# A hybrid trunk step: the two one-strip expert items read gate and up weights by whole rows of 3584 columns

**Profile.** The page is one execution under the profiler, slowest core; times in us unless marked ns, Lnnn a source line. Parts: engine busy times, 40 slices in busy tenths (PEclk is TensorE's granted clock), DMA queues, the critical chain, the costliest instruction groups (busy, mean ns, idle before and its releaser), DMA issues.

```text
span 1706.9 us, 29318 instructions
## 1 busy us (share of the span) xinstructions
PE 1634.9 (96%) x12917; PEld 1045.6 (61%) x12917; DVE 710.5 (42%) x1071; ACT 560.5 (33%) x876; POOL 98.5 (6%) x110
## 2 busy tenths in 40 slices
PE   6999999999999999999899979999999998899998
PEld 4799988999999799998765323333333332333323
DVE  3577678544445677777886111101001002011112
ACT  3545545443334555555554111111011111111111
POOL 3120033000000020032000000000000000000000
PEclk9999999999999999999999989999999999999999
DMA  9564587877766644446788999999998999999996
GB/s 355 158 242 155 197 296 225 298 255 278 271 233 227 210 164 145 148 168 231 281 318 320 410 413 413 414 409 413 409 406 327 390 394 412 410 414 413 407 416 267
DMA packets 159455, 525.43 MB, mean 308 GB/s; under 512 B 5204, under 2 KB 11570, under 8 KB 152160
## 3 DMA queue, kind: packets, MB, share of 16 engines
q1 hardware_dynamic: 157088, 519.68, 79.5%
q0 software_dynamic: 2240, 3.88, 0.9%
HBM read 521.80 MB, written 1.74 MB: 307 GB/s over the span
## 4 chain that ended last, share of the span: by engine, by line
PE 78%; DVE 8%; DMA 8%; ACT 2%; SPq 2%; issue 2%; POOL 1%; ACTq 0%; DVEq 0%; POOLq 0%
PE ps L1924 12%; PE ps L1926 11%; PE ps L1925 11%; PE ps L2539 11%; PE ps L2449 9%; PE ps L2444 6%; DMA raw<-in_w_e_gate_dram 3%; PE ps L2460 2%; PE ps L2436 2%; PE ps L1930 2%; DVE wlo L1203 2%; SPq L612 2%; DMA e_raw<-in_w_e_gate_dram 2%; PE ps L2376 2%; PE ps L1994 2%
## 5 line engine op out<-in xcount | busy, mean ns | idle before, releaser
L1924 PE MATMUL ps<-acts_hi,whi 128*128 128x256 f32 x1600 | 460.2, 288 | 10.4 <-DVE wlo L1203 4.7
L1925 PE MATMUL ps<-acts_lo,whi 128*128 128x256 f32 x1600 | 452.5, 283 | 0.0
L1926 PE MATMUL ps<-acts_hi,wlo 128*128 128x256 f32 x1600 | 452.4, 283 | 0.0
L1203 DVE TENSOR_TENSOR wlo<-raw,whi 128x1024 fp32r<-128x1024 f32 (+1 forms) x220 | 266.9, 1254 | 170.0 <-ACT whi L747 169.7
L1924 PEld LDWEIGHTS ps<-acts_hi,whi 128*128 128x128 f32 x1600 | 306.5, 192 | 28.6 <-issue 20.9
L1925 PEld LDWEIGHTS ps<-acts_lo,whi 128*128 128x128 f32 x1600 | 306.6, 192 | 0.8 <-issue 0.7
L1926 PEld LDWEIGHTS ps<-acts_hi,wlo 128*128 128x128 f32 x1600 | 306.5, 192 | 0.0
L747 ACT ACTIVATE whi<-raw 128x1024 fp32r<-128x1024 f32 (+1 forms) x220 | 219.8, 1050 | 72.0 <-PE ps L1926 25.8
L2444 PE MATMUL ps<-e_raw,KTt 128*32 128x512 f32 x384 | 167.5, 592 | 1.1 <-DMA e_raw<-in_w_e_gate_dram 0.6
L2449 PE MATMUL ps<-e_raw,KTt 128*32 128x512 f32 x1104 | 161.2, 592 | 0.0
L2539 PE MATMUL ps<-e_raw,QT 128*32 128x512 f32 x1040 | 146.7, 599 | 0.0
(11 more groups left out here) (359 smaller groups left out, 2218.1 us busy)
## 6 DMA issues: line engine op xcount, KB each, us to landing
e_raw<-in_w_e_down_dram SPq DMA_DIRECT2D x38, 2048.0 KB, 19.0
e_raw<-in_w_e_gate_dram SPq DMA_DIRECT2D x36, 2048.0 KB, 16.5
e_raw<-in_w_e_up_dram SPq DMA_DIRECT2D x34, 2048.0 KB, 18.8
raw<-in_w_ada_dram SPq DMA_DIRECT2D x24, 2048.0 KB, 8.7
raw<-in_w_in_dram SPq DMA_DIRECT2D x22, 2048.0 KB, 8.2
raw<-in_w_e_up_dram SPq DMA_DIRECT2D x22, 2048.0 KB, 13.7
raw<-in_w_e_gate_dram SPq DMA_DIRECT2D x20, 2048.0 KB, 17.4
raw<-in_w_e_down_dram SPq DMA_DIRECT2D x18, 2048.0 KB, 16.4
```

What stands on the lines that cost most here:

```text
L1203: tt(w, part, h.bitcast(F32), ALU.subtract).then_inc(lo_piece, 1)
L1924: mm(out, a_hi, b_hi, start=start, stop=False, skip_group_check=shared)
L1925: mm(out, a_hi, b_lo, start=False, stop=False, skip_group_check=shared)
L1926: return mm(out, a_lo, b_hi, start=False, stop=stop, skip_group_check=shared)
```

**Timings so far.**

- median of 3 runs: 1713.93 us (1713.37 to 1716.54)
- the profiled execution: 1708.8 us
- its span: 1706.9 us
- TensorE (PE) busy: 1634.9 us, 96%
- VectorE (DVE) busy: 710.5 us, 42%
- ScalarE (ACT) busy: 560.5 us, 33%
- DMA, mean of the span: 308 GB/s, 525.43 MB

**Computes.**

```python
def swiglu(h, w_g, w_u, w_d):
    return (jax.nn.silu(h @ w_g) * (h @ w_u)) @ w_d

def moe_swiglu(h, w_router, w_g, w_u, w_d):
    t = h.reshape(-1, D_MODEL)                     # 256 tokens x 1024
    logits = (t @ w_router).astype(jnp.float32)
    top_v, top_i = lax.top_k(logits, TOP_K)        # 2 of 8
    top_w = jax.nn.softmax(top_v, axis=-1)
    gate = jnp.sum(jax.nn.one_hot(top_i, N_EXPERTS) * top_w[..., None], axis=1)
    out = jnp.zeros_like(t)
    for e in range(N_EXPERTS):                     # w_g, w_u: 1024 x 3584, w_d: 3584 x 1024, float32
        out = out + gate[:, e:e + 1] * swiglu(t, w_g[e], w_u[e], w_d[e])
    return out
```

**Change tried.** For a one-strip item the order of loads is now eight pairs (up row, gate row), one pair for each K tile, and then the seven down chunks: 23 transfers in place of 21. A row transfer brings one K tile of all 3584 columns (14336 bytes from each of 128 partitions, 1.75 MiB) and leaves 512 of a slot's 4096 columns unused. TensorE works off K tile by K tile and keeps all fourteen sums open until the last; only then do SiLU, the product, the turn and the seven down chunks follow. A slot of rows 0 to 6 is given back by a semaphore of its own.

```diff
+LONE_LOADS = [(_kind, _k) for _k in range(KT) for _kind in ("up_row", "gate_row")] + [("down", _c) for _c in range(CHUNKS)]
+ROWS_BACK = KT - 1
+
+def loads_of(i):
+    return LONE_LOADS if strips_of(i) == 1 else E_LOADS
...
-            j = E_LOADS.index((kind, ch))
+            j = loads_of(i).index((kind, ch))
+            if kind in ("up_row", "gate_row"):
+                return j, e_slot[e_place(j, i)][:, 0:DFF]
...
-                kind, ch = E_LOADS[j]
-                if isinstance(i, int) and i == 0 and kind != "down":
+                kind, ch = loads_of(i)[j]
+                if kind in ("up_row", "gate_row"):
+                    if ch < ROWS_BACK:
+                        sp.wait_ge(row_done, ROWS_BACK * lone_before(i) + ch + 1)
+                    else:
+                        sp.wait_ge(gate_done, i * CHUNKS)
+                        sp.wait_ge(up_done, i * CHUNKS)
+                elif isinstance(i, int) and i == 0 and kind != "down":
...
-                for j, (kind, ch) in enumerate(E_LOADS):
-                    if kind == "down":
+                for j, (kind, ch) in enumerate(loads_of(i)):
+                    if kind in ("up_row", "gate_row"):
+                        w = w_e_gate if kind == "gate_row" else w_e_up
+                        src = w[0, bass.ds(e, 1), :, :].rearrange("a (p k) n -> p (a k) n", p=P)[:, ch, :]
+                    elif kind == "down":
...
-                if S == 1:
-                    for k in range(depth):
-                        end = last and k == depth - 1
-                        for n in range(wide):
-                            for w, s, done in ((wg, 2 * n, gate_done), (wu, 2 * n + 1, up_done)):
-                                ins = mm(strip(lone_bank(ch), s), tokens(k0 + k, 0), cols(w, k, n),
-                                         start=first and k == 0, stop=end)
-                                if end:
-                                    ins.then_inc(done, 1)
...
+            def lone_row(k, i, u):
+
+                wu = landed("up_row", k, i, u)
+                wg = landed("gate_row", k, i, u)
+                for ch in range(CHUNKS):
+                    for w, s, done in ((wg, 2 * (ch % 2), gate_done), (wu, 2 * (ch % 2) + 1, up_done)):
+                        ins = mm(strip(lone_bank(ch), s), xe[:, k, 0:STRIP], w[:, 512 * ch:512 * ch + 512],
+                                 start=k == 0, stop=k == KT - 1)
+                        if k == KT - 1:
+                            ins.then_inc(done, 1)
+                        elif ch == CHUNKS - 1:
+                            if w is wu:
+                                ins.then_inc(row_done, 1)
+                            elif k in (1, 3, 5):
+                                ins.then_inc(step_done, 1)
...
+                if S == 1:
+                    for k in range(KT):
+                        lone_row(k, i, u)
+                        if k == 0:
+                            scatter(prior, strips_before(i), range(2), SCATTER_BANKS)
+                        if k == 1:
+                            pe.wait_ge(item_added, i * 4 - 2)
+                            scatter(prior, strips_before(i), range(2, 4), SCATTER_BANKS)
+                    turn_hidden(1, 0, i)
+                    for ch in range(CHUNKS - 1):
+                        down(1, ch, i, u)
+                    pe.wait_ge(selT_kept, i + 1)
+                    gather(i + 2, more, more)
+                    down(1, CHUNKS - 1, i, u)
+                    return
```

More of the change, by code:

```diff
@@ L135, with loads_since_first, lone_before @@
 LOADS = len(E_LOADS)
+LONE_LOADS = [(_kind, _k) for _k in range(KT) for _kind in ("up_row", "gate_row")] + [("down", _c) for _c in range(CHUNKS)]
+ROWS_BACK = KT - 1
+def loads_of(i):
+    return LONE_LOADS if strips_of(i) == 1 else E_LOADS
+def loads_since_first(i):
+    return sum(len(loads_of(m)) for m in range(1, i))
+def lone_before(i):
+    return sum(1 for n in ITEM_STRIPS[:i] if n == 1)
 def lone_bank(ch):
@@ L157, in e_place @@
         return j % FIRST_SLOTS
-    return E_RING[(LOADS * (i - 1) + j if isinstance(i, int) else LOADS * (FIXED - 1) + j % LOOP_SLOTS) % E_SLOTS]
+    return E_RING[(loads_since_first(i) + j if isinstance(i, int) else loads_since_first(FIXED) + j % LOOP_SLOTS) % E_SLOTS]
 def loads_before(place, j, i):
-    return [(jj, ii) for ii in range(i + 1) for jj in range(LOADS if ii < i else j) if e_place(jj, ii) == place]
+    return [(jj, ii) for ii in range(i + 1) for jj in range(len(loads_of(ii)) if ii < i else j) if e_place(jj, ii) == place]
 def split_part(m):
@@ L458, in build @@
          mask_done, pos_done, tab_done, staged, sel_done, selT_t, selT_kept, xe_t, xe_kept,
-         gate_done, up_done, part_done, up_parted, up_sum, e_hid, e_turn, e_kept, down_done, y_parted, y_first, y_kept, sc_fill,
+         gate_done, up_done, part_done, up_parted, up_sum, row_done, e_hid, e_turn, e_kept, down_done, y_parted, y_first, y_kept, sc_fill,
          res_turned, res_kept, sc_gated, pair_exp, item_added, out_ready, y_stored, lg_kept, lg_turned, gap_done, xe_split) = map(sem, (
@@ L462, in build @@
              "mask_done pos_done tab_done staged sel_done selT_t selT_kept xe_t xe_kept "
-             "gate_done up_done part_done up_parted up_sum e_hid e_turn e_kept down_done y_parted y_first y_kept sc_fill "
+             "gate_done up_done part_done up_parted up_sum row_done e_hid e_turn e_kept down_done y_parted y_first y_kept sc_fill "
              "res_turned res_kept sc_gated pair_exp item_added out_ready y_stored lg_kept lg_turned gap_done xe_split").split())
```

**Outcome.** The kernel needs nearly the same time, 0.44% more.

The changed kernel takes 1719.68 us (median of 13 runs, 1714.37 to 1724.76), the kernel before 1711.05 us in runs beside it (13 runs, 1709.24 to 1716.54). The ratio is 1.0044, with a 95% interval of 1.0032 to 1.0055: slower by 0.44%, or about 7.5 us (the two medians lie 8.6 us apart).

The account below looks back on a forecast made before the run. The prediction took TensorE to bound three-strip items and weight loads one-strip items. Some 4 us of delay in each of two one-strip items gave 1713.9 + 8 = 1722 us, range 1711 to 1731 us.

Parts of the forecast that it names:

- Transfers put off into the one-strip items: Items 1 and 5: eight row transfers, each 0.262 MB (0.64 us) short, put off up to 5 us into each item.
- queued transfers shelter: Starts of items 1 and 5: transfers still queued hide part of the delay, leaving some 4 us each, 8 us together.
- The delay is carried on: Behind item 1 three TensorE-bound items pass it on; behind item 5 the queue is full, with 3 us TensorE slack in item 7.
- Nothing of the removed waits lies on the path: Items 1 and 5: removing TensorE waits and down-chunk interleaving gains nothing, since the last weights' landing ends the item.
- Lower clock, 1 or 2 us: Seven down chunks behind the last row: begun at a lower clock, they may add 1 or 2 us.
- Longer runs "may give that back": Row transfers: longer runs of 14336 bytes may give back the 1 or 2 us of the down chunks' lower clock.
- The prediction's case for a faster kernel: Row loads: long runs 3% faster save 4 us on 59 MB; with smaller slots sheltered, 1709 us; chance 0.12 (over 0.2% faster).

**Why the prediction was right.**

The main cause of the loss is that a row of 3584 columns leaves an eighth of its slot empty, so that the ring of nine slots holds less when TensorE comes to a one-strip item, that is, to one of the two experts with few tokens (items 1 and 5). Inside these two items the changed kernel still had to load 34.3 and 34.7 MB. With the slots filled (seven transfers of 4096 columns in place of eight of 3584) it was 32.3 and 32.6 MB, and the kernel took 1710.41 us, against 1719.74 us for the changed kernel with one wait off the path taken away, timed beside it. That is 9.3 us (7.8 us by the means), about as much as the whole loss.

- **Transfers put off into the one-strip items.** The prediction said some 4 us for each item, from eight transfers that are each 0.262 MB short, less what queued transfers shelter. Filling the slots took 2.0 and 2.1 MB out of the two items, which is eight times 0.262, and shortened them by 4.4 and 4.3 us. This step was right in kind and size. One reading behind it was not: the prediction took 385 GB/s in the 10 us around the start of item 1 for a queue short of work, but the DMA share there is 1.00, and the 20 us up to item 1 ran at 414 GB/s and a share of 1.02. In the kernel before the engines were short earlier, at 289 and 338 GB/s between 904 and 944 us.
- **The delay is carried on.** It was said that three TensorE-bound items behind item 1 would pass it on, and that the DMA queue would stay full behind item 5. From item 1 to the end the changed kernel was 8.0 us longer by the traces: 2.8 us in item 1, 3.4 in items 2 to 4, 3.3 in item 5, and 1.5 less behind the start of item 6 (218.2 against 219.7 us). The prediction had kept the whole delay. Three more kernels, with filled slots, with the order changed alone and with a wait taken away, took 219.1 to 219.5 us there, so part of the 1.5 may be scatter.
- **Nothing of the removed waits lies on the path.** The price of nothing came out: the kernel with the order of the change and the transfers of before has lost these waits and the interleaving too, and took 1713.83 us, no less than the 1711.22 before. The reason given for it holds for item 1 alone. At the end of item 5 the kernel before was held by TensorE's own last 25 us, without a wait for the gate of item 6; with the order changed TensorE was done sooner, waited 2.8 us for that gate, and the item took 80.2 us in place of 80.5. The wait that the change adds is off the path as well: TensorE's first down chunks waited 6.5 us for VectorE over the two one-strip items, and with this wait taken away the kernel took 1719.74 us, against 1719.68 us with it.
- **Lower clock, 1 or 2 us.** The step gave it to the down chunks behind the last row. It was found elsewhere: TensorE idled 3.5 us ahead of item 2 and did its first groups at half speed (0.76 us in place of 0.38), which cost 1.7 us. The size was right by luck. Behind as long a wait ahead of item 6 the clock was at full speed, and the two kernels with full slots (rows cut to fill them, and the transfers of before in the new order) waited 2.9 and 2.6 us ahead of item 2 and went on at full speed, so this 1.7 us is a part of the 9.3 and not beside it.
- **Longer runs "may give that back".** This term, 1 or 2 us, was too small if the medians are right: between two kernels with the same order of loads and full slots the time fell by 3.4 us (1713.83 to 1710.41), by the means by 1.8. Long runs moved 428 GB/s where runs of 4 KB alone moved 401 and 405. The prediction's case for a faster kernel had asked for 3% more rate; the rate was 3 to 4% above the 413 and 414 of the same stretches before, but the smaller slots took more than it gave. The Trainium skill, "DMA: Bandwidth & Descriptors", section "Anatomy of one DMA — SWDGE (gpsimd) path", puts the moving of data at bytes over 436 GB/s for transfers that GpSimd issues. The 428 GB/s of long runs, issued here by SyncE, come near to that.
- **The order itself was priced at nothing.** With the order changed alone the ratio to before is 1.0013, with an interval of 1.0003 to 1.0024. So the three terms are, by medians: +2.6 us for the order, -3.4 us for long runs, +9.3 us for the smaller slots. They add up to 8.5 us because each is the step from one measured kernel to the next, so the sum proves nothing.

That the forecast of 8 us lies so near to the measured 7.5 is in part luck: the smaller slots cost what was said, and what was left out or put too small, the order on one side and the long runs on the other, nearly cancel. The 1722 us themselves started from 1713.9 us for the kernel before, which had a median of 1711.05 us in the longer series.

What stays open is the term of the order. Of the 2.1 us that its trace shows behind the start of item 1, 1.7 lie in items 2 to 4. They go with a granted clock that fell at the end of item 4, in the trace of the changed kernel (0.83 between 1410 and 1420 us) and in those of the three other kernels (filled slots, order alone, a wait taken away), but not in the one trace of the kernel before. Chance is the likelier reason. At the end of item 0, where TensorE does the same work in all five kernels, the clock fell in the traces of the kernel before (0.83 between 950 and 960 us), of the changed one and of the one with filled slots, but not in the other two. And over the timed runs the mean granted clock was no lower with the order changed alone (0.989 in 12 runs) than before (0.988 in 23). No run here proves it.

**What to carry to other kernels.**

In a ring of fixed slots count the reach of the loads in bytes, not in transfers: here transfers that filled 7/8 of their slots left 2 MB more to load in each item that DMA bounds, behind one that TensorE bounds, and this was the 9.3 us. Keep the slot full and let the compute side cut its tiles out of it; here each 512-column block of a row still lay whole in one transfer of 4096, and the kernel was level with the one before (1710.41 against 1711.22 us). To see such a loss, take the bytes that come inside an item and not the waits for slots: those were as long with the slots filled (54 us in all, 50 with the short rows). When a trace of one execution differs by more than the timed medians, align the two traces at the first instruction that the change can reach.

**What the runs showed of the hardware.**

- Runs of 14336 or 16384 bytes from HBM filled the DMA engines at 427 to 428 GB/s in the full stretches of items 1 and 5, runs of 4096 bytes at 401 and 405, although the engines' busy share was 1.00 or 1.01 for the long runs and 1.04 and 1.05 for the short ones. In one and the same trace the rate rose from 405 to 430 GB/s when runs of 4096 bytes gave way to runs of 16384. The prediction had taken 411 for both.
- Item 1 began between 960.1 and 971.5 us in five profiled executions, although TensorE does the same work ahead of it in all of them.
- TensorE's granted clock fell at the end of item 0 in three of five traces with the same work, and behind a wait of 3.5 us in three of four cases (0.76, 0.76 and 0.60 of full speed over the next 7 us, and once 1.00).
